# Decays for the chunks of a gated delta rule: spread over the partitions by TensorE instead of by a broadcast DMA, and masked by a second matmul instead of on GpSimd

## The chip, the cores and the metric

One Trainium2 chip, all 8 cores. Every core runs the same program on its own copy of the inputs and writes 256 of the 2048 rows of the output; no core waits for another. The metric is the device time in microseconds of the slowest core. The kernel before takes 906.22 us in the median of 3 runs (905.81 to 910.97).

## The reference, cut to what matters

A decoder block: RMS norm, one wide input projection, three token mixers (gated DeltaNet, differential attention, gated short convolution), gates, a branch projection, a merge, an output projection, a norm and the residual. Only the first mixer matters here. Its sequence is cut into chunks, and each chunk needs, for each of 4 heads, a matrix of decays built from the cumulated log decays g:

```python
g = jnp.cumsum(to_chunks(g), axis=-1)
decay = jnp.exp(jnp.where(tril, g[..., :, None] - g[..., None, :], -jnp.inf))
lower = jnp.where(strict, jnp.einsum('bhncd,bhnsd->bhncs', k_beta, k) * decay, 0.0)
unit_lower = lower + jnp.eye(GDN_CHUNK, dtype=lower.dtype)
sol = lax.linalg.triangular_solve(unit_lower, rhs, left_side=True, lower=True,
                                  unit_diagonal=True)
```

`lower` is the strictly lower part of the product of the chunk's keys with themselves, times beta and the decays. The kernel uses chunks of 128 rows: 16 chunks (TILES), 4 heads (H) of 128 features.

## The kernel before

**Layout.** Activations lie transposed, features on the 128 partitions. Every float32 product with a weight is made of three float32r matmuls (`mm3`, L952 to L954): high part times high part, high times low, low times high. A weight block of 128 columns comes in by a SyncE DMA (`w_full`), ScalarE rounds it to its high part (`wide_high`), GpSimd subtracts to get the low part (`wide_low`).

**Stages.** (1) The inputs are split and the first units of the full-sequence projection run. (2) The other full-sequence units: a unit is 128 output columns for all 2048 positions, in four blocks (`full_block`, 24 matmuls of 512 columns each). Units of kinds k and v are taken out of PSUM by VectorE (`take_block`), put through a causal convolution (`finish_unit`, four passes over 128x2048) and a Silu on ScalarE (`full_unit`), and stored in HBM (`kv_saved`). The small unit "ab" gives beta and g; between the units, VectorE, ScalarE and TensorE make small tables of it: cumulated decays `cum` (column per chunk and head), their transposed rows `cum_rows`, the exponentials `e_last` and `k_decay`, made by ScalarE after the last k/v unit. (3) The beats: the last 8 units (K and V of the attention), 32 blocks, called beats. Beside them the chunks are prepared and the lower matrices inverted. (4) The core's own columns and the serial chunk recurrence. (5) Attention. (6) Merge and output.

**The beats.** Every engine's queue is written out by hand as a loop over n = 0 to 31. Chunk c enters at beat n = c + 2 (GRAM_FROM). What each engine does of it, in the order of its queue:

- SyncE, `load_gram(c+1)` in beat c+2: waits until the key product two chunks back is made, loads the keys `kT` of chunk c+1 (L632); waits for GpSimd's sum two back and for the store of the lower matrix four back; then broadcasts that chunk's cumulated decays, 4 x 128 numbers, from HBM to all 128 partitions of `dec` (L636, 256 KB). Then it stores the turned keys of chunk c-1 (L640) and the lower matrix of chunk c-2 (L644).
- GpSimd, beat c+2: adds the causal mask to `dec` (L869): 1e30 where the decay must vanish, 0 elsewhere.
- TensorE, beat c+2: the block of the beat, then four transposes of the keys of chunk c into bank 5 (the turn, L1026), then the product of the keys of chunk c-1 with themselves (the key product, `heads`, L958).
- ScalarE, beat c+2: waits for the turn of chunk c (L1463), copies it out (`ktok_a`), squares it for the norms, takes the logarithm; then, for chunk c-1, the coefficients and the four exponentials of `dec` with the coefficients as bias (L1479), counted in `C["dec"]`; then its part of the beat's block.
- VectorE: `log_coef` for chunk c in beat c+3, `chunk_low` (key product times decays, L1900) in beat c+4, then takes the beat's block out of PSUM; from beat 13 on a sixth, from beat 20 on an eighth of the inverse of the 32x32 diagonal blocks of eight chunks (`inverse_rows`).

The wait of SyncE and its broadcast, and the mask:

```python
need(sp, C["cumM"], c - 1)
need(sp, low_st[c % 2], 16 * (c // 2 - 1))
sp.dma_start(dec[c % DECS][:, :, :], cum_rows[c].partition_broadcast(P)).then_inc(cumB_ld[c % 2], 16)
...
pool.wait_ge(cumB_ld[c % 2], 16 * (c // 2 + 1))
tt(dec[c % DECS][:, :, :], dec[c % DECS][:, :, :], per_head(mask_lo), ALU.add).then_inc(C["cumM"], 1)
```

**PSUM.** In the beats the blocks go round banks 0 to 4, the turn uses bank 5, the key products banks 6 and 7. Ahead of beat 0 TensorE waits for table step 9 of VectorE (`tab_v`), reached in unit 7. ScalarE's table steps are counted in `tab_a`: 1 to 5 in units 3 and 4, 6 and 7 by `e_last` and `k_decay` (L1451, L1452), which stand in its queue behind the Silu of the last v unit (L1400) and behind a table load.

Of the kernel before, what the change touches and what calls it, by code (L numbers as in the profile page):

```python
# [21 lines left out]
F32 = mybir.dt.float32  # L22
F32R = mybir.dt.float32r
ALU = mybir.AluOpType
# [66 lines left out]
FULL_BANKS, BEAT_BANKS = 7, 5  # L91
# [93 lines left out]
def build(nc, x_pieces, x_own, consts_in, vecs_in, w_full, w_ab_in, w_own, alibi_in, a_log, dt_bias, lam_vecs,  # L185
          norm_post, w_branch, w_out, out):
    with ExitStack() as ctx:
# [14 lines left out]
        class Room:  # L202
# [5 lines left out]
            def __call__(self, name, shape, dt=F32):  # L208
# [9 lines left out]
        keep = Room(BASE)  # L218
        consts = keep("consts", [P, 6, P])
        ident, ones, triu, mask_lo, mask_up, pair32 = [consts[:, n, :] for n in range(6)]  # L220
        vec = keep("vec", [P, VECS])
        diff_w = keep("diff_w", [P, 1])
        lam_in = keep("lam_in", [P, 4, QK_DIM])
        lam_s = keep("lam_s", [P, 4])
        neg_lam = keep("neg_lam", [P, 1])
        head_in = keep("head_in", [P, 2, H])
        tab = {n: keep("tab_" + n, [P, TILES * H]) for n in
               ("g", "cum", "ncum", "tot", "e_last", "k_decay", "lnb", "cumlnb", "ss", "lnss")}
        ab_cols = keep("ab_cols", [P, TILES, 4 * H])
        ab_sum = keep("ab_sum", [P, TILES, 2 * H])  # L230
        ab_exp = keep("ab_exp", [P, TILES, 2 * H])
        log_coef = keep("log_coef", [P, TILES, 2 * H])
        coef = keep("coef", [P, TILES, 2 * H])
        neg_coef = ab_exp[:, :, 0:H]
        cum_rows_sb = keep("cum_rows_sb", [TILES * H, P])
        w_ab = keep("w_ab", [P, KT, 4 * H], F32R)
        w_ab_raw = keep("w_ab_raw", [P, KT, 2 * H])
# [180 lines left out]
        cum_rows = dram("cum_rows", (TILES, H, P))  # L418
        low_all = dram("low_all", (TILES, H, P, P))
# [133 lines left out]
        def _(sp):  # L553
# [75 lines left out]
            def load_gram(c):  # L629

                need(sp, C["gram"], c - 1)
                sp.dma_start(kT[c % 2][:, :, :], kv_saved[0:H, :, c * P:(c + 1) * P].rearrange("u p r -> p u r")  # L632
                             ).then_inc(kT_ld[c % 2], 16)
                need(sp, C["cumM"], c - 1)
                need(sp, low_st[c % 2], 16 * (c // 2 - 1))
                sp.dma_start(dec[c % DECS][:, :, :], cum_rows[c].partition_broadcast(P)).then_inc(cumB_ld[c % 2], 16)  # L636
# [32 lines left out]
            sp.wait_ge(cum_stored, 16)  # L669
# [156 lines left out]
        def _(pool):  # L826
# [37 lines left out]
            for n, (u, rb) in enumerate(BEATS):  # L864
                c = n - GRAM_FROM
                if 0 <= c < TILES:

                    pool.wait_ge(cumB_ld[c % 2], 16 * (c // 2 + 1))
                    tt(dec[c % DECS][:, :, :], dec[c % DECS][:, :, :], per_head(mask_lo), ALU.add).then_inc(C["cumM"], 1)  # L869
# [79 lines left out]
        def _(pe):  # L949
# [65 lines left out]

            pe.wait_ge(tab_v, 9)
            for n, (u, rb) in enumerate(BEATS):
                full_block(u, rb)
# [290 lines left out]
        def _(act):  # L1309
# [117 lines left out]
            for u in range(BEAT_UNIT):  # L1427
# [10 lines left out]
                if u == AB + 5:  # L1438
                    act.wait_ge(tab_v, 9)
                    act.dma_start(cum_rows.rearrange("c h r -> (c h) r"), cum_rows_sb[:, :]).then_inc(cum_stored, 16)  # L1440
                full_unit(u)
# [10 lines left out]
            f(tab["k_decay"][:, :], tab["k_decay"][:, :], ACT.Exp).then_inc(tab_a, 1)  # L1452

# [6 lines left out]
            for n, (u, rb) in enumerate(BEATS):  # L1460
# [13 lines left out]
                if 0 <= c < TILES:  # L1474
                    act.wait_ge(C["logc"], c + 1)
                    f(coef[:, c, :], log_coef[:, c, :], ACT.Exp).then_inc(C["coef"], 1)
                    act.wait_ge(C["cumM"], c + 1)
                    for h in range(H):
                        last = f(dec[c % DECS][:, h, :], dec[c % DECS][:, h, :], ACT.Exp, scale=-1.0,  # L1479
                                 bias=log_coef[:, c, h:h + 1])  # L1480
# [226 lines left out]
        def _(dve):  # L1707
# [133 lines left out]
            def table_rows():  # L1841
                n = TILES * H
                dve.wait_ge(tab_mm, 3)
                dve.tensor_copy(cum_rows_sb[:, :], bank[7][0:n, 2 * n:2 * n + P]).then_inc(tab_v, 1)

# [390 lines left out]
```

## Time and profile before

| | |
|---|---|
| median of 3 runs | 906.22 us |
| span of the profiled execution (slowest core, 2) | 916.5 us; its cores 888.0 to 916.5 us |
| TensorE busy | 840.5 us, 92% |
| VectorE, ScalarE, GpSimd busy | 56%, 39%, 42% |
| time of the profiled execution beside its span | not listed; the span stands for it |
| broadcasts of `cum_rows` in the beats | 16 x 256 KB |

The span runs from the first to the last instruction of the slowest core. A busy share is an average over all stages; what a stage is bound by is read from its own stretch of the timeline and from the waits there. The granted clock of TensorE is given as a share of 2.4 GHz: 1.00 is 2.4 GHz, 0.50 is 1.2 GHz. TensorE's matmuls overlap in the rows, so the distance between starts, not the duration, gives their rate.

### The profile page before, as it was taken

Reading aid. Unit: us, or ns where it says so; the run is one execution under the profiler, and the core shown is the slowest. Engines: PE = TensorE matmul, PEld = TensorE weight load, DVE = VectorE, ACT = ScalarE, POOL = GpSimd, SP = SyncE. Lnnn points to the kernel's source line nnn. Section 1 sums busy time; section 2 is a strip of 40 time slices with the busy share of each in tenths; the row PEclk is TensorE's granted clock in tenths of the full one; section 3 lists DMA queues with packets and bytes.
Section 4 is the critical chain, followed back from the end, with each engine's and each line's share of the span. In section 5 each row is a group of like instructions: output and inputs, shape, how many; then the busy total and the mean of one; then the engine's idle time right before and its main releaser. Section 6 shows DMA issues by size and latency. Waiting matters only on the chain.

```text
span 916.5 us, 13716 instructions; the slowest of 8 cores (888.0 to 916.5 us)
## 1 busy us (share of the span) xinstructions
PE 840.5 (92%) x5193; PEld 730.7 (80%) x5193; DVE 510.9 (56%) x938; ACT 353.7 (39%) x671; POOL 386.7 (42%) x227
## 2 busy tenths in 40 slices
PE   3999999999987979989989999999996799999787
PEld 2765888888866857868979999989985699999776
DVE  6987538666211249769543354545515575563793
ACT  5762113111544545300322333324334456655742
POOL 3871111120432424111455666647645386634560
PEclk9999999999989989999989999989997799999999
DMA  7431112116698779451797767656688655817941
GB/s 209 138 115 69 69 69 69 69 70 115 143 179 194 203 203 260 109 168 58 192 259 177 188 183 217 179 138 171 215 192 247 186 134 172 224 42 218 314 152 47
DMA packets 113730, 145.72 MB, mean 159 GB/s; under 512 B 32192, under 2 KB 80512, under 8 KB 110208
## 3 DMA queue, kind: packets, MB, share of 16 engines
q1 hardware_dynamic: 104944, 121.73, 49.3%
q10 hardware_dynamic: 8720, 23.11, 8.8%
q8 instruction: 42, 0.69, 0.3%
q14 instruction: 24, 0.20, 0.1%
HBM read 108.08 MB, written 36.73 MB: 158 GB/s over the span
## 4 chain that ended last, share of the span: by engine, by line
PE 60%; DMA 19%; DVE 11%; SPq 4%; issue 2%; ACT 2%; POOL 1%; DVEq 0%; ACTq 0%
PE bank L952 14%; PE bank L954 13%; PE bank L953 13%; PE bank L958 8%; DMA low_all<-dec 7%; DMA gates<-gate_st 5%; DVE xT_lo L1712 4%; PE bank L1180 2%; DVE inv_prod L1709 2%; PE bank L1215 2%; PE bank L979 2%; DMA stage<-x_pieces 2%; PE bank L1201 2%; DVE s_buf L1712 1%; SPq L653 1%
## 5 line engine op out<-in xcount | busy, mean ns | idle before, releaser
L828 POOL TENSOR_TENSOR w_r<-w_slot,w_r 128x1024 fp32r<-128x1024 f32 (+1 forms) x69 | 179.8, 2606 | 250.0 <-ACT w_r L1311 247.2
L952 PE MATMUL bank<-xT_hi,w_r 128*128 128x512 f32 x512 | 208.6, 407 | 20.9 <-DVE xT_lo L1712 16.1
L953 PE MATMUL bank<-xT_lo,w_r 128*128 128x512 f32 x512 | 203.0, 397 | 0.0
L954 PE MATMUL bank<-xT_hi,w_r 128*128 128x512 f32 x512 | 202.9, 396 | 0.0
L952 PE MATMUL bank<-xo_hi,w_r 128*128 128x256 f32 (+1 forms) x448 | 133.6, 298 | 11.2 <-DVE gate_st L1709 9.3
L1311 ACT ACTIVATE w_r<-w_slot 128x1024 fp32r<-128x1024 f32 (+1 forms) x73 | 74.5, 1040 | 178.0 <-DMA w_slot<-w_full 95.6
L952 PEld LDWEIGHTS bank<-xT_hi,w_r 128*128 128x128 f32 x512 | 98.6, 193 | 47.5 <-DVE xT_lo L1712 12.0
L953 PE MATMUL bank<-xo_lo,w_r 128*128 128x256 f32 (+1 forms) x448 | 129.0, 288 | 0.0
L954 PE MATMUL bank<-xo_hi,w_r 128*128 128x256 f32 (+1 forms) x448 | 128.7, 287 | 0.0
L954 PEld LDWEIGHTS bank<-xT_hi,w_r 128*128 128x128 f32 x512 | 98.3, 192 | 21.2
L953 PEld LDWEIGHTS bank<-xT_lo,w_r 128*128 128x128 f32 x512 | 98.8, 193 | 20.2 <-issue 0.7
L952 PEld LDWEIGHTS bank<-xo_hi,w_r 128*128 128x128 f32 x448 | 87.5, 195 | 13.9 <-issue 10.3
L953 PEld LDWEIGHTS bank<-xo_lo,w_r 128*128 128x128 f32 x448 | 87.7, 196 | 0.6 <-issue 0.2
L954 PEld LDWEIGHTS bank<-xo_hi,w_r 128*128 128x128 f32 x448 | 87.6, 196 | 0.0
L1712 DVE SCALAR_TENSOR_TENSOR stage<-raw,vec,stage 128x2048 f32<-128x2048 f32 x24 | 64.5, 2688 | 0.9
L828 POOL TENSOR_TENSOR raw<-raw,stage 128x512 fp32r<-128x512 f32 x16 | 17.5, 1094 | 92.7 <-ACT stage L1311 92.7
L1709 DVE TENSOR_TENSOR inv_prod<-inv_Tt,inv_L 128x2 f32<-128x2 f32 (+45 forms) x122 | 46.4, 420 | 9.2 <-DMA inv_L<-low_all 9.1
L1709 DVE TENSOR_TENSOR state<-state_d,bank 128x512 f32<-128x512 f32 x15 | 10.3, 688 | 70.4 <-PE bank L958 70.3
L2068 DVE CUSTOM_DVE_ANT_0 s_buf<-bank,alibi 128x512 f32<-128x512 f32 x64 | 40.2, 669 | 16.7 <-PE bank L1180 16.4
L1712 DVE SCALAR_TENSOR_TENSOR xT_lo<-stage,vec,xT_hi 128x512 fp32r<-128x512 f32 x32 | 47.5, 1540 | 2.3 <-ACT xT_hi L1311 2.2
L828 POOL TENSOR_TENSOR pairM<-low,consts 128x512 f32<-128x512 f32 x16 | 20.8, 1302 | 65.9 <-DMA ktok<-ktok_all 65.9
L828 POOL TENSOR_TENSOR wb_lo<-wb_raw,wb_hi 128x512 fp32r<-128x512 f32 x24 | 36.9, 1570 | 21.8 <-ACT wb_hi L1311 21.8
(213 smaller groups left out, 1490.9 us busy)
## 6 DMA issues: line engine op xcount, KB each, us to landing
w_slot<-w_own SPq DMA_DIRECT2D x56, 512.0 KB, 4.7
kv_saved<-stage ACTq DMA_DIRECT2D x8, 1024.0 KB, 4.0
k_in<-k_parts SPq DMA_DIRECT2D x8, 1024.0 KB, 14.0
w_slot<-w_full SPq DMA_DIRECT2D x15, 512.0 KB, 4.6
stage<-x_pieces SPq DMA_DIRECT2D x6, 1024.0 KB, 5.9
wb_raw<-w_branch SPq DMA_DIRECT2D x24, 256.0 KB, 6.4
kT<-kv_saved SPq DMA_DIRECT2D x16, 256.0 KB, 5.8
dec<-cum_rows SPq DMA_DIRECT2D x16, 256.0 KB, 5.7
```

Of the source, the lines that this page charges most:

```text
L828: return pool.tensor_tensor(out_, a, b, op)
L952: pe.matmul(dst, lhs[0], rhs[0], start=first, stop=False)
L953: pe.matmul(dst, lhs[0], rhs[1], start=False, stop=False)
L954: return pe.matmul(dst, lhs[1], rhs[0], start=False, stop=last)
L958: last = pe.matmul(dst[:, h * P:(h + 1) * P], lhs[:, h, :], rhs[:, h, :], start=True, stop=True)
L979: last = pe.matmul(dst[0:4 * H, :], w_ab[:, k, :], x[:, k, cols], start=start, stop=stop)
L1180: last = pe.matmul(bank[n % SCORE_BANKS][:, 0:w], q_in[:, h, m, part, t * P:(t + 1) * P].bitcast(F32R), k_in[h % 2][:, m, g * R:g * R + w] ...
L1201: last = pe.transpose(dst[:, k * P:(k + 1) * P], s_buf[j % 2][:, 0, at:at + P], ident)
L1311: return act.activation(out_, in_, func, **kw)
L1709: return dve.tensor_tensor(out_, a, b, op)
L1712: return dve.scalar_tensor_tensor(out_, a, s, b, op0, op1)
L2068: dve.tensor_tensor_reduce(s_buf[p][:, m, g * R:g * R + w], bank[n % SCORE_BANKS][:, 0:w], alibi[:, t, g * R:g * R + w], 1.0, -3e38, ALU.a ...
```

## The change

The cumulated decays of a chunk are no longer broadcast by DMA. They are split in a high and a low float32r part (`cum_hi`, `cum_lo`, VectorE), stored in HBM as two rows per chunk (`cum_parts`), and loaded as two rows of 512 numbers on two partitions (`cum_row`, two buffers, 4 KB). TensorE multiplies them with two rows of ones, which puts their sum on all 128 partitions of a PSUM bank (`CUM_BANK`, 4), and adds the mask by a second matmul, identity times mask, into the same bank (`spread_cum`). ScalarE's four exponentials read that bank and write `dec`. GpSimd's mask is gone. The wait for the store of the lower matrix four back moves from SyncE to ScalarE, ahead of the exponentials. The beats' blocks go round four banks, not five. Three constants are rounded to float32r by ScalarE, behind `k_decay`, and TensorE waits for them ahead of beat 0. Some tables move in SBUF to make room.

```diff
-FULL_BANKS, BEAT_BANKS = 7, 5
+FULL_BANKS, BEAT_BANKS, CUM_BANK = 7, 4, 4
...
+        cum_row = [nc.alloc_sbuf_tensor_at(f"cum_row{n}", [P, R], F32, offset=CUM_AT + n * R * 4) for n in range(2)]
...
@@ sync, load_gram
                 need(sp, C["cumM"], c - 1)
-                need(sp, low_st[c % 2], 16 * (c // 2 - 1))
-                sp.dma_start(dec[c % DECS][:, :, :], cum_rows[c].partition_broadcast(P)).then_inc(cumB_ld[c % 2], 16)
+                sp.dma_start(cum_row[c % 2][0:2, :], cum_parts[:, c].rearrange("t h r -> t (h r)")
+                             ).then_inc(cumB_ld[c % 2], 16)
...
-            sp.wait_ge(cum_stored, 16)
+            sp.wait_ge(cum_stored, 48)
@@ gpsimd, beats
-                c = n - GRAM_FROM
-                if 0 <= c < TILES:
-
-                    pool.wait_ge(cumB_ld[c % 2], 16 * (c // 2 + 1))
-                    tt(dec[c % DECS][:, :, :], dec[c % DECS][:, :, :], per_head(mask_lo), ALU.add).then_inc(C["cumM"], 1)
@@ tensor
+            def spread_cum(c):
+
+                pe.wait_ge(cumB_ld[c % 2], 16 * (c // 2 + 1))
+                need(pe, C["dec"], c)
+                pe.matmul(bank[CUM_BANK][:, :], ones_r[0:2, :], cum_row[c % 2][0:2, :].bitcast(F32R), start=True,
+                          stop=False)
+                pe.matmul(bank[CUM_BANK][:, :], ident_r[:, :], per_head(mask_r[:, :]), start=False, stop=True
+                          ).then_inc(C["cumM"], 1)
+
             pe.wait_ge(tab_v, 9)
+            pe.wait_ge(tab_a, 10)
             for n, (u, rb) in enumerate(BEATS):
+                if 0 <= n - GRAM_FROM - 1 < TILES:
+                    if n == GRAM_FROM + 1:
+                        pe.wait_ge(evac, BLOCK_AT[BEATS[0]])
+                    spread_cum(n - GRAM_FROM - 1)
                 full_block(u, rb)
@@ scalar
                 if u == AB + 5:
-                    act.wait_ge(tab_v, 9)
+                    act.wait_ge(tab_v, 11)
                     act.dma_start(cum_rows.rearrange("c h r -> (c h) r"), cum_rows_sb[:, :]).then_inc(cum_stored, 16)
+                    for part, rows in enumerate((cum_hi, cum_lo)):
+                        act.dma_start(cum_parts[part].rearrange("c h r -> (c h) r"), rows[:, :].bitcast(F32)
+                                      ).then_inc(cum_stored, 16)
...
             f(tab["k_decay"][:, :], tab["k_decay"][:, :], ACT.Exp).then_inc(tab_a, 1)
+            act.wait_ge(tab_a, 7)
+            act.wait_ge(tab_v, 11)
+            for rounded, at in ((ident_r, 0), (ones_r, 1), (mask_r, 3)):
+                f(rounded[:, :], consts[:, at, :], ACT.Copy).then_inc(tab_a, 1)
...
                     act.wait_ge(C["cumM"], c + 1)
+                    need(act, low_st[c % 2], 16 * (c // 2 - 1))
                     for h in range(H):
-                        last = f(dec[c % DECS][:, h, :], dec[c % DECS][:, h, :], ACT.Exp, scale=-1.0,
+                        last = f(dec[c % DECS][:, h, :], hp(bank[CUM_BANK])[:, h, :], ACT.Exp, scale=-1.0,
                                  bias=log_coef[:, c, h:h + 1])
@@ vector, table_rows
+                dve.wait_ge(tab_v, 9)
+                dve.tensor_copy(cum_hi[:, :], cum_rows_sb[:, :]).then_inc(tab_v, 1)
+                dve.wait_ge(tab_v, 10)
+                tt(cum_lo[:, :], cum_rows_sb[:, :], cum_hi[:, :].bitcast(F32), ALU.subtract).then_inc(tab_v, 1)
```

## Rows read from the trace of the kernel before

**Rows 1.** The page, chain that ended last: shares by engine, then by line.

```profile
PE 60%; DMA 19%; DVE 11%; SPq 4%; issue 2%; ACT 2%; POOL 1%; DVEq 0%; ACTq 0%
PE bank L952 14%; PE bank L954 13%; PE bank L953 13%; PE bank L958 8%; DMA low_all<-dec 7%; DMA gates<-gate_st 5%; DVE xT_lo L1712 4%; PE bank L1180 2%; DVE inv_prod L1709 2%; PE bank L1215 2%; PE bank L979 2%; DMA stage<-x_pieces 2%; PE bank L1201 2%; DVE s_buf L1712 1%; SPq L653 1%
```

**Rows 2.** Timeline of core 2, turns of the keys: start us, duration us, [idle before]

```profile
236.37 0.60 PE L1026 MATMUL bank<-consts,kT 128*128 128x128 f32 x4
...
304.79 0.60 PE L1026 MATMUL bank<-consts,kT 128*128 128x128 f32 x4
311.60 0.60 PE L1026 MATMUL bank<-consts,kT 128*128 128x128 f32 x4
...
363.35 0.66 PE L1026 MATMUL bank<-consts,kT 128*128 128x128 f32 x4 [0.94 <-DMA kT<-kv_saved]
```

**Rows 3.** Waits of PE, 236 to 364 us (total, times, longest); DMA issues there (median to landing)

```profile
PE bank L1026 <- DMA kT<-kv_saved: 13.2, 7, 4.3
...
ktok_all<-ktok_a SPq DMA_DIRECT2D x15, 256.0 KB, 5.8
kT<-kv_saved SPq DMA_DIRECT2D x14, 256.0 KB, 5.8
```

**Rows 4.** Timeline of core 2 around the first beat: TensorE, then ScalarE

```profile
219.82 0.39 PE L954 MATMUL bank<-xT_hi,w_r 128*128 128x512 f32 x1
220.05 0.39 PE L952 MATMUL bank<-xT_hi,w_r 128*128 128x512 f32 x1
...
233.22 0.24 ACT L1311 ACTIVATE tab_k_decay<-tab_k_decay 128x64 f32<-128x64 f32 x1
```

**Rows 5.** The tile dec: ns min/median/max, first and last start; who waited (us, times)

```profile
L828 POOL TENSOR_TENSOR dec<-dec,consts x16: 1271/1292/1698, 240.6 to 364.0; 128x512 f32<-128x512 f32 x16
...
  POOL dec L828: 17.5, 9
```

**Rows 6.** Timeline of core 7: a turn, a square, the next block, the exponentials

```profile
239.40 0.60 PE L1026 MATMUL bank<-consts,kT 128*128 128x128 f32 x4
...
240.65 0.47 PE L952 MATMUL bank<-xT_hi,w_r 128*128 128x512 f32 x1
240.66 0.26 ACT L1311 ACTIVATE bank<-bank 128x128 f32<-128x128 f32 x1
...
242.21 1.27 ACT L1311 ACTIVATE dec<-dec,log_coef 128x128 f32<-128x128 f32 x4
```

**Rows 7.** Timeline rows with waits; windows behind each (clock before DMA share)

```profile
694.85 0.55 PE L952 MATMUL bank<-xo_hi,w_r 128*128 128x256 f32 x1 [9.30 <-DVE gate_st L1709]
694.80:699.40 4.60, 4.55 (x21) 4.58 (x22) 3.31 (x5) 3.21 (x4) 2.89 (x2) 0.50 0.75 249
...
328.05 0.66 PE L1026 MATMUL bank<-consts,kT 128*128 128x128 f32 x4 [2.45 <-DMA kT<-kv_saved]
328.40:331.40 3.00, 3.00 (x20) 2.66 (x19) 1.04 (x3) 0.00 (x0) 0.78 (x1) 1.00 0.67 124
...
288.95 0.66 PE L1026 MATMUL bank<-consts,kT 128*128 128x128 f32 x4 [2.49 <-DMA kT<-kv_saved]
289.60:293.00 3.40, 3.40 (x14) 3.01 (x13) 0.23 (x2) 2.61 (x13) 1.79 (x2) 0.50 0.78 185
```

**Rows 8.** Timeline of core 2: first inverse, last key product, last decay product

```profile
336.22 0.16 DVE L1709 TENSOR_TENSOR inv_prod<-inv_Tt,inv_L 128x1 f32<-128x1 f32 x1 [6.53 <-DMA inv_L<-low_all]
...
370.21 1.05 PE L958 MATMUL bank<-kT 128*128 128x128 f32 x8
...
382.11 0.69 DVE L1709 TENSOR_TENSOR dec<-bank,dec 128x512 f32<-128x512 f32 x1 [0.21 <-DVE inv_Tt L1891]
```

**Rows 9.** Spans and clocks of two cores; core 7's turns, first and last start

```profile
core 2: 916.5 us, clock 0.964
core 7: 895.1 us, clock 0.974
...
L1026 PE MATMUL bank<-consts,kT x64: 270/273/421, 233.5 to 347.3; 128*128 128x128 f32 x64
```

More of the change, by code:

```diff
@@ L218, in build @@
         keep = Room(BASE)
+        CONSTS_AT = keep.at
         consts = keep("consts", [P, 6, P])
         ident, ones, triu, mask_lo, mask_up, pair32 = [consts[:, n, :] for n in range(6)]
+        ident_r, mask_r = [nc.alloc_sbuf_tensor_at(n, [P, P], F32R, offset=CONSTS_AT + at * P * 4)
+                           for n, at in (("ident_r", 2), ("mask_r", 3))]
         vec = keep("vec", [P, VECS])
         diff_w = keep("diff_w", [P, 1])
+        CUM_AT = keep.at
         lam_in = keep("lam_in", [P, 4, QK_DIM])
+        ab_cols = keep("ab_cols", [P, TILES, 4 * H])
+        ab_sum = keep("ab_sum", [P, TILES, 2 * H])
+        cum_rows_sb = keep("cum_rows_sb", [TILES * H, P])
+        w_ab = keep("w_ab", [P, KT, 4 * H], F32R)
+        w_ab_raw = keep("w_ab_raw", [P, KT, 2 * H])
+        keep.at = CUM_AT + 2 * R * 4
+        cum_row = [nc.alloc_sbuf_tensor_at(f"cum_row{n}", [P, R], F32, offset=CUM_AT + n * R * 4) for n in range(2)]
         lam_s = keep("lam_s", [P, 4])
@@ L226, in build @@
         head_in = keep("head_in", [P, 2, H])
+        ones_r = nc.alloc_sbuf_tensor_at("ones_r", [P, P], F32R, offset=keep.at)
         tab = {n: keep("tab_" + n, [P, TILES * H]) for n in
-               ("g", "cum", "ncum", "tot", "e_last", "k_decay", "lnb", "cumlnb", "ss", "lnss")}
-        ab_cols = keep("ab_cols", [P, TILES, 4 * H])
-        ab_sum = keep("ab_sum", [P, TILES, 2 * H])
+               ("g", "tot", "cum", "ncum", "e_last", "k_decay", "lnb", "cumlnb", "ss", "lnss")}
         ab_exp = keep("ab_exp", [P, TILES, 2 * H])
+        PARTS_AT = keep.at
         log_coef = keep("log_coef", [P, TILES, 2 * H])
         coef = keep("coef", [P, TILES, 2 * H])
+        cum_hi = nc.alloc_sbuf_tensor_at("cum_hi", [TILES * H, P], F32R, offset=PARTS_AT)
+        cum_lo = nc.alloc_sbuf_tensor_at("cum_lo", [TILES * H, P], F32R, offset=PARTS_AT + P * 4)
         neg_coef = ab_exp[:, :, 0:H]
-        cum_rows_sb = keep("cum_rows_sb", [TILES * H, P])
-        w_ab = keep("w_ab", [P, KT, 4 * H], F32R)
-        w_ab_raw = keep("w_ab_raw", [P, KT, 2 * H])
         rs_own = keep("rs_own", [P, R])
@@ L418, in build @@
         cum_rows = dram("cum_rows", (TILES, H, P))
+        cum_parts = dram("cum_parts", (2, TILES, H, P))
         low_all = dram("low_all", (TILES, H, P, P))
```

## The prediction

> **What bounds the kernel now.** I read the page first, its chain of work that ended last: 60% TensorE and 19% DMA [rows 1]. So anything that puts TensorE to waiting is paid for, unless it already waits there. The changed lines belong to one stage, the 32 beats of K and V blocks; in beats 2 to 18 the chunks' decay matrices are made beside them. I number chunks by c: in beat n TensorE turns the keys of chunk n-2 and multiplies the keys of chunk n-3.
>
> The timeline of that stage gives the beat's floor: from one turn to the next, undisturbed, 311.60 - 304.79 = 6.81 us [rows 2]; a 512-column matmul is issued every 0.23 us (219.82, 220.05) [rows 4]. The 16 turns run from 236.37 to 363.35 us, 126.98 us for 15 intervals; the first has no key product and takes 5.9, so the floor is 5.9 + 14 x 6.81 = 101.2, and 25.8 us are lost [rows 2]. The waits name the half of it, 13.2 us for the key loads [rows 3]; the rest is a wait for ScalarE's squares and half clock behind the longest waits. The stage before is TensorE without a gap, and beat 0 starts at 220.05, the moment the last block of the unit before is done [rows 4].
>
> The chain blames the stores of the decay matrices (low_all, 7%) [rows 1]: SyncE issues the broadcast load only when the last such store has landed. Nobody but GpSimd waited for that load, 17.5 us, and GpSimd's sum has slack [rows 5].
>
> **The change part by part**, as a sum on core 2.
>
> *The new wait ahead of beat 0.* TensorE now asks for tab_a 10, three counts past the last one there is today. ScalarE raises 6 and 7 with e_last and k_decay, which stand in its queue behind the last convolution's Silu. The second of them starts at 233.22 and is done at 233.46 [rows 4]. The three copies of 128x128 behind them are not in the trace; the nearest rows are 0.26 us (bank to bank) and 0.32 us (four decay exponentials in 1.27) [rows 6], so about 0.9 us: 234.4. TensorE would be there at 220.05. Cost 14.4 us. All of TensorE's queue is behind it; VectorE and ScalarE have nothing to work ahead on, as they consume its blocks. After an idle of 9.30 us elsewhere, 4.6 us of work ran at clock 0.50, that is 1.2 GHz [rows 7]; half of it is lost, 2.3 us. Together **+16.7**. From below, nothing can hide the wait.
>
> *The matmuls.* Sixteen pairs of 512 columns at 0.23: **+7.3**. Two rows of weights save nothing in columns; the same rate is the nearest row.
>
> *The wait inside each beat.* There is one bank for the spread decays, so spread_cum(c) waits until ScalarE has taken chunk c-1 (dec at c). Spread_cum(c) is the first thing in beat c+3; ScalarE takes chunk c-1 in its beat c+2, after the turn of chunk c, which is nearly the last thing in TensorE's beat c+2. So TensorE turns the keys, multiplies, and then stands until ScalarE has copied the keys, squared them, taken the logarithm, and done the four exponentials. On core 7, where ScalarE waited for nothing but the turn, this is 239.40 (turn) to 242.21 + 1.27 = 243.48, or 4.08 us, and TensorE's next block began at 240.65, 1.25 after the turn [rows 6]. With 0.05 for the semaphore, an estimate, each stall is 4.08 + 0.05 - 1.25 = 2.88 us. Reading PSUM could shorten each exponential to the 0.26 of the squares, and the chain before it may run a little tighter: bounds 2.4 and 2.9, and I take 2.88, the row of the same instruction. Chunks 1 to 15 pay it: **+43.2**. The period becomes 6.81 + 0.45 + 2.88 = 10.14 us.
>
> *What goes.* At 10.14 us a beat, key loads of 5.8 us and key stores of 5.8 us [rows 3] have landed before they are asked for, also because SyncE no longer stands behind the low_all store before it issues the key store. All 25.8 us go: **-25.8**. Sixteen 256 KB broadcasts become 4 KB, and GpSimd's 16 sums of 1.29 us vanish [rows 5]; worth nothing beyond this, as nobody waits for them. The store wait that moves to ScalarE's queue is for a chunk four back, landed three beats ago: nothing. In the table stage, ScalarE's two extra DMA issues and VectorE's two small operations stand where both wait for TensorE's blocks, and SyncE's first load waits for the second-last convolution anyway: nothing. Four banks in place of five leave VectorE three blocks of slack: nothing.
>
> *Given back by VectorE.* The last decay product ends the stage: it is 382.11 for a key product at 370.21, because VectorE's first inverse, from 336.22 on, kept it full [rows 8]. Those 45.9 us hold five beats' other work of 1.9 each and six groups, so a group is 6.1 us. At 10.1 us a beat VectorE keeps up, and the product comes one group and an evacuation after the last block, about 6.8 us late instead of 11.9: **-5.1**. Behind it the order is serial: store, inverse loads, the weights for beat 24, for which TensorE waits, the second inverse. The shift goes to the end whole.
>
> *The clock.* Each stall leaves TensorE idle some 2.65 us. Two waits for keys at the same line, of 2.45 us on core 2 and of 2.49 on core 0: after the first the clock stood at 1.00, after the second it was 0.50 for 3.4 us [rows 7], which costs half of that, 1.7. Half of 15 stalls at 1.7: **+12.8**. With none it is 0, with all 25.5.
>
> The Trainium skill ("TensorE: Matmul & The Clock Gate", section on psum-queue depth-cycling) says that idling between groups of matmuls often enough makes the clock swing, at a cost in throughput. It speaks against this change; taken for every stall it is the first rival below, taken for none the sum is 12.8 lower.
>
> Sum: 16.7 + 7.3 + 43.2 - 25.8 - 5.1 + 12.8 = **+49.1 us**. The profiled execution's span is that of core 2, 916.5 us, 10.3 over the median of 906.22 [rows 9]. Core 2 lost more here than others: core 7's last turn is at 347.3 [rows 9], 16 us earlier. Such a core slips by more, up to that 16, but ends at 895.1 now and so not later than core 2. I put the sum on the median: 906.2 + 49.1 = **955**.
>
> **The rivals.**
> *The clock falls after every stall.* Same waits, 25.5 in place of 12.8: **968**. For: stall after stall of the length at which it is a toss in rows 7. Against: one of the two kept full speed.
> *Only the first wait binds.* If ScalarE finished with the previous chunk within 1.25 us of the turn, beats would be 7.26 us. Then turn 11 comes at 236.4 + 16.7 + 6.35 + 72.6 = 332.1 where it is 328.05, VectorE's full inverse ends near 382 as now, and other cores slip a few us: **910**. Against it: the 4.08 us.
> *Faster.* The mechanism is the release of the DMA rings: with the broadcasts gone and SyncE not held, the key loads land in time. It decides only if neither semaphore wait does, that is if tab_a 10 is there by 220.05 and each dec count within 1.25 us of a turn. Then turn 11 comes at 236.37 + 6.35 + 72.6 = 315.3, 12.8 us early, and VectorE's inverse with it: **893**. For it: the 25.8 us; against it: 233.22 for the count before those it needs [rows 4].
> That the change does not do what it says I see no room for; both matmuls and both waits are in the queue.
>
> **How the numbers follow.** Forecast 0.61 (range of its own 940 to 965), clock after every stall 0.27, only the first wait 0.08, faster 0.04. The predicted time is the forecast's, 955 us. Its bounds: stalls of 2.4 take 7 off, no halving 12.8; the higher case with some loss more ends at 974. 934 to 974 leaves out the two low cases (0.12) and some 0.06 at the ends. About 1% is what a measurement of this kernel tells from no change: 910 lies within it. Faster 0.03, within 1% 0.06 (the 0.01 left of the faster case, 0.05 of the first-wait case), slower 0.91.
>
> **What would show it.** In the profile after: TensorE's first block of the beats waits some 14 us for ScalarE; the first spread matmul of beats 4 to 18 waits 2.5 to 3 us for ScalarE's exponentials; turns 10.1 us apart, 11.8 where the clock halved; no waits for key loads; all cores closer together when the inverse starts. It is wrong if the turns are under 8 us apart, or if beat 0 starts before 230, or if time returns in the chunk stage behind it.

## The result: 970 us, slower by 6.9%

| | before | after |
|---|---|---|
| median of the runs, us | 906.01 (902.86 to 910.97, 4 runs) | 970.26 (965.72 to 972.44, 4 runs) |
| ratio to before | | 1.0686, 95% interval 1.0633 to 1.0739 |
| profiled execution: time, span of its slowest core | not listed, 916.5 us | 965.7, 963.9 us |
| median of the eight cores' spans | 896.5 us | 956.9 us |

The time is slower, as forecast, and inside the stated range of 934 to 974. The point, 955, was 15 us low, and 970 lies outside the 940 to 965 that the prediction gave its forecast by itself. The ratios leave disturbed executions out and the medians beside them don't, so the two can differ by some tenths of a per cent, and the profiles of experiments 5 and 6 are of executions that were left out. From the page of the changed kernel, its span and the chain that ended last, by engine and by line:

```profile
span 963.9 us, 13789 instructions; the slowest of 8 cores (947.3 to 963.9 us)
...
PE 70%; DMA 11%; ACT 6%; DVE 5%; issue 3%; SPq 3%; POOL 1%; POOLq 0%; DVEq 0%; ACTq 0%
PE bank L958 17%; PE bank L959 16%; PE bank L960 16%; PE bank L964 7%; DMA gates<-gate_st 4%; DMA stage<-x_pieces 2%; PE bank L1235 2%; DVE xT_lo L1740 2%; PE bank L1200 2%; ACT bank L1331 2%; PE bank L1221 2%; PE bank L985 2%; ACT dec L1331 2%; DVE s_buf L1740 1%; SPq L732 1%
```

Against [rows 1] the stores of the decays (7%) have left the chain, and ScalarE, 2% before, stands in it with 6%. That is the shape of the change: a DMA out of the way, an engine in it. TensorE's waits from 215 to 430 us on core 0 say how much (engine and line, waited for: us in total, times, longest):

```profile
PE bank L1026 <- ACT dec L1331: 42.0, 15, 5.8
PE bank L958 <- issue: 14.1, 1, 14.1
```

L1026 is the first spread matmul, L958 the first matmul of a block. No wait for key loads is left (13.2 us in [rows 3]); such a load now lands in 3.1 us (the medians of the cores are 2.8 to 3.2), where it was 5.8 on core 2 and 4.5 to 5.8 over the cores.

**The first wait**, timeline of core 0, the answer to [rows 4]:

```profile
232.77 0.24 ACT L1331 ACTIVATE tab_k_decay<-tab_k_decay 128x64 f32<-128x64 f32 x1
...
233.45 0.29 ACT L1331 ACTIVATE mask_r<-consts 128x128 fp32r<-128x128 f32 x1
233.84 0.76 PE L958 MATMUL bank<-xT_hi,w_r 128*128 128x512 f32 x1 [14.07 <-issue]
```

TensorE had been done at 219.8 and starts 0.1 us behind the last of the three new copies. That the page names "issue" as releaser hides a wait on a semaphore of ScalarE: the copies just before it are the evidence.

**One stall inside a beat**, core 0, the answer to [rows 6]:

```profile
279.55 0.60 PE L1046 MATMUL bank<-consts,kT 128*128 128x128 f32 x4
...
280.19 0.60 ACT L1331 ACTIVATE ktok_a<-bank 128x512 f32<-128x512 f32 x1 [6.46 <-PE bank L1046]
...
282.06 0.30 ACT L1331 ACTIVATE tab_lnss<-tab_ss,vec 128x4 f32<-128x4 f32 x1
...
282.36 1.12 ACT L1331 ACTIVATE dec<-bank,log_coef 128x128 f32<-128x128 f32 x4
...
283.63 0.46 PE L1026 MATMUL bank<-cum_row,ones_r 2*128 2x512 f32 x1 [2.59 <-ACT dec L1331]
284.02 0.50 PE L1028 MATMUL bank<-mask_r,ident_r 128*128 128x512 f32 x1
...
284.36 0.39 PE L958 MATMUL bank<-xT_hi,w_r 128*128 128x512 f32 x1
...
289.83 0.60 PE L1046 MATMUL bank<-consts,kT 128*128 128x128 f32 x4
```

Turn, the keys' copy, four squares, logarithm, coefficient, exponentials, and only then TensorE's next instruction: 283.63 - 279.55 = 4.08 us in which it works 1.5. ScalarE itself sat idle for 6.46 us until the turn came. Each of the two engines waits for the other once a beat, and the period is 4.08 + 0.73 (the pair) + 5.47 (the block) = 10.28 us. On every core at least 14 of the 15 waits are 2.58 to 2.61 us.

**Where the 60 us are.** Medians over the eight cores, from their timelines:

| us | first turn | last turn | last key product | last decay product | time |
|---|---|---|---|---|---|
| before | 236.0 | 352.8 | 359.7 | 370.1 | 906.0 |
| after | 251.9 | 413.9 | 425.0 | 430.5 | 970.3 |

The last decay product moved by 60.4, the median span also by 60.4: nothing came back in the chunk stage and nothing more was lost there. The last key product is the mark to divide by, since the fifteenth stall stands between the last turn and it. So 15.9 us arise ahead of the first turn, 49.4 between it and the last key product, and 5.0 return behind that. Timeline of core 2, last key product and last decay product, the answer to [rows 8]:

```profile
417.66 1.05 PE L964 MATMUL bank<-kT 128*128 128x128 f32 x8
...
423.15 0.69 DVE L1737 TENSOR_TENSOR dec<-bank,dec 128x512 f32<-128x512 f32 x1 [0.21 <-DVE inv_Tt L1923]
```

The medians of the times differ by 64.3 us, 3.9 more than the positions: the profiled execution of the changed kernel, 965.7, is the quickest of its four.

### The profile page after: what moved, and what is told of

Its sections match the earlier page's. It is cut to its first block, busy times and chain, and to the rows that moved or that the text cites. A ratio compares the mean times of both kernels' runs of the same rounds, so it can differ in the third digit from the quotient of the medians.

```text
span 963.9 us, 13789 instructions; the slowest of 8 cores (947.3 to 963.9 us)
## 1 busy us (share of the span) xinstructions
PE 855.8 (89%) x5225; PEld 738.9 (77%) x5225; DVE 496.6 (52%) x940; ACT 350.2 (36%) x674; POOL 364.5 (38%) x211
## 4 chain that ended last, share of the span: by engine, by line
PE 70%; DMA 11%; ACT 6%; DVE 5%; issue 3%; SPq 3%; POOL 1%; POOLq 0%; DVEq 0%; ACTq 0%
PE bank L958 17%; PE bank L959 16%; PE bank L960 16%; PE bank L964 7%; DMA gates<-gate_st 4%; DMA stage<-x_pieces 2%; PE bank L1235 2%; DVE xT_lo L1740 2%; PE bank L1200 2%; ACT bank L1331 2%; PE bank L1221 2%; PE bank L985 2%; ACT dec L1331 2%; DVE s_buf L1740 1%; SPq L732 1%
## 5 line engine op out<-in xcount | busy, mean ns | idle before, releaser
L958 PE MATMUL bank<-xT_hi,w_r 128*128 128x512 f32 x512 | 210.3, 411 | 28.1 <-issue 14.1
L960 PE MATMUL bank<-xT_hi,w_r 128*128 128x512 f32 x512 | 206.1, 402 | 0.0
L959 PE MATMUL bank<-xT_lo,w_r 128*128 128x512 f32 x512 | 206.0, 402 | 0.0
L958 PEld LDWEIGHTS bank<-xT_hi,w_r 128*128 128x128 f32 x512 | 100.7, 197 | 56.1 <-issue 23.2
L958 PE MATMUL bank<-xo_hi,w_r 128*128 128x256 f32 (+1 forms) x448 | 131.8, 294 | 10.6 <-DVE gate_st L1737 9.4
L960 PE MATMUL bank<-xo_hi,w_r 128*128 128x256 f32 (+1 forms) x448 | 126.9, 283 | 0.0
L960 PEld LDWEIGHTS bank<-xT_hi,w_r 128*128 128x128 f32 x512 | 100.0, 195 | 22.0
L958 PEld LDWEIGHTS bank<-xo_hi,w_r 128*128 128x128 f32 x448 | 85.7, 191 | 13.5 <-issue 10.4
L960 PEld LDWEIGHTS bank<-xo_hi,w_r 128*128 128x128 f32 x448 | 85.7, 191 | 0.0
L1737 DVE TENSOR_TENSOR raw<-bank,rs_pre 128x512 f32<-128x512 f32 (+1 forms) x39 | 26.0, 684 | 98.3 <-PE bank L960 86.0
L1331 ACT ACTIVATE ktok_a<-bank 128x512 f32<-128x512 f32 x16 | 9.6, 597 | 110.1 <-PE bank L1046 100.4
L1740 DVE SCALAR_TENSOR_TENSOR xT_lo<-stage,vec,xT_hi 128x512 fp32r<-128x512 f32 x32 | 43.2, 1404 | 5.7 <-ACT xT_hi L1331 5.5
```

The source lines that it names most:

```text
L958: pe.matmul(dst, lhs[0], rhs[0], start=first, stop=False)
L959: pe.matmul(dst, lhs[0], rhs[1], start=False, stop=False)
L960: return pe.matmul(dst, lhs[1], rhs[0], start=False, stop=last)
L1331: return act.activation(out_, in_, func, **kw)
L1737: return dve.tensor_tensor(out_, a, b, op)
L1740: return dve.scalar_tensor_tensor(out_, a, s, b, op0, op1)
```

## The experiments

Theory A is the prediction's: two waits of TensorE for ScalarE, independent of each other, and a price of two matmuls. Experiments 1 to 3 take the waits away, 4 and 5 put them into the kernel before, 6 asks what had delayed the key loads, 7 prices the two-row matmul, 9 removes the stall in a second way, and 8, 10, 11 and 12 follow a wait that nobody had forecast. Positions are medians over the cores.

| run | first turn | last turn | last product | time, us | ratio to before, 95% |
|---|---|---|---|---|---|
| 1 late spread | 251.0 | 366.5 | 380.5 | 916.7 | 1.0153 (1.0087 to 1.0218) |
| 2 late table | 235.7 | 396.0 | 411.7 | 951.4 | 1.0530 (1.0456 to 1.0605) |
| 3 both | 234.6 | 350.4 | 364.6 | 898.6 | 0.9949 (0.9915 to 0.9983) |
| 4 before + first wait | 251.9 | 365.6 | 383.9 | 917.0 | 1.0158 (1.0093 to 1.0223) |
| 5 before + wait per beat | 236.4 | 400.7 | 415.9 | 956.4 | 1.0513 (1.0429 to 1.0597) |
| 6 before, queue freed | 235.4 | 353.1 | 369.5 | 912.1 | 1.0011 (0.9961 to 1.0061) |
| 7 both, 128 rows | 235.6 | 345.8 | 361.2 | 897.4 | 0.9908 (0.9872 to 0.9944) |
| 8 the same, loads first | 235.4 | 348.6 | 361.8 | 898.9 | 0.9910 (0.9879 to 0.9942) |
| 9 two banks | 237.1 | 351.9 | 367.2 | 900.3 | 0.9928 (0.9898 to 0.9958) |
| 10 seventh, late inverse | 237.1 | 347.3 | 364.4 | 905.7 | 0.9975 (0.9937 to 1.0014) |
| 11 after, store first | 252.5 | 413.8 | 429.5 | 963.6 | 1.0604 (1.0549 to 1.0659) |
| 12 seventh, store first | 236.0 | 345.8 | 364.3 | 898.0 | 0.9898 (0.9865 to 0.9931) |

### 1. The spread matmuls behind the block

```diff
                         pe.wait_ge(evac, BLOCK_AT[BEATS[0]])
-                    spread_cum(n - GRAM_FROM - 1)
                 full_block(u, rb)
+                    spread_cum(n - GRAM_FROM - 1)
```

> The changed kernel with the two spread matmuls and their waits put behind the beat's block instead of ahead of it; nothing else. Theory A (the wait for ScalarE's exponentials, 2.6 us idle in 15 beats, is what costs): the exponentials are done some 5 us before the matmuls are reached, the 15 waits vanish, turns stand about 7.3 us apart instead of 10.3, and some 45 us go: about 924 us. Theory B (the stalls hide key loads, which become the bound when beats are short): turns 8.0 to 8.5 us apart with waits for key loads, about 935 us. Theory C (VectorE's inverse sets the end of the stage whatever TensorE does): under 30 us are gained, above 940 us.

53.6 us less than the changed kernel. Turns stand 7.65 us apart on every core; of the 15 stalls one is left (core 0):

```profile
PE bank L958 <- issue: 14.1, 1, 14.1
PE bank L1026 <- ACT dec L1331: 1.5, 1, 1.5
```

So the stalls, with the half clock behind them, are worth some 50 us (53.6 by the medians, 48 by the ratios), and the order of two instructions in TensorE's queue decides over all of it: the matmuls and the bank are the same.

### 2. The first wait at the first spread matmul

```diff
             pe.wait_ge(tab_v, 9)
-            pe.wait_ge(tab_a, 10)
...
                         pe.wait_ge(evac, BLOCK_AT[BEATS[0]])
+                        pe.wait_ge(tab_a, 10)
```

> The changed kernel with the wait for the rounded constants moved from ahead of beat 0 to ahead of the first spread matmul in beat 3; nothing else. Theory A (the wait ahead of beat 0 goes to the end whole, with the half clock behind it): TensorE runs through into beat 0, 14.1 us of idle and some 2 to 3 us of half clock go, about 954 us. Rival (the engines behind catch part of it up, since VectorE's convolution still holds the first blocks of the beats back): 6 to 10 us are gained, 960 to 964 us.

18.9 us less; the first turn is back at 235.7. The copies are wanted three beats later than they were asked for. The stalls stayed at 2.58.

### 3. Both

> The changed kernel with both moves: spread matmuls behind the block, constants asked for in beat 3. Theory A (the two waits are all that the change costs; what is left is 7.3 us of matmuls against freed DMA rings): within 1% of the kernel before, about 905 us, turns 7.3 us apart, no waits for key loads. Rival (freed rings give more than the matmuls take, since the kernel before loses 12 to 26 us in this stage): about 895 us. Other rival (SyncE's queue or VectorE's inverse holds the stage as before): 910 us or more.

898.6, the first version that is faster than the kernel before, by 0.5% (0.2 to 0.9%). The parts add up: against this run the first wait alone costs 18.1 us (experiment 1), the stalls alone 52.8 (experiment 2), both 71.7 in the changed kernel, where the sum is 70.9 (by the ratios, which allow for another set of runs, 2.0 and 5.8 points for 7.4, a gap within their intervals). What the change brings when it waits for nothing is small, since the beat of 7.65 us is 0.84 longer than the floor of 6.81 and eats 12.6 of the 16 us that the late key loads cost.

### 4. The first wait in the kernel before

```diff
             pe.wait_ge(tab_v, 9)
+            pe.wait_ge(tab_a, 7)
             for n, (u, rb) in enumerate(BEATS):
```

> The kernel before with one wait added: TensorE waits for table step 7 of ScalarE ahead of beat 0; nothing else. Theory A (that wait alone costs its whole idle time and the clock): some 13.5 us of idle and 2.5 us of half clock, 922 us. Rival (the DMA queues and SyncE, which run ahead during the wait, give part back in the first beats): 8 to 11 us, 914 to 917 us.

+12 us (1.6% by the ratio), at the upper edge of the rival's range. TensorE waited 13.3 us and the first turn came 15.9 late, the last only 12.8: the key loads were late less often (2.9 to 11.9 us of waits by core, 6.0 to 13.9 before), and less half clock stood between the turns (median 3.4 us, 8.5 before). In a kernel that already waits behind it, a wait is worth less than its length.

### 5. The wait of each beat in the kernel before

```diff
             for n, (u, rb) in enumerate(BEATS):
+                if 0 <= n - GRAM_FROM - 1 < TILES:
+                    need(pe, C["dec"], n - GRAM_FROM - 1)
                 full_block(u, rb)
```

> The kernel before with one wait added in each of beats 4 to 18: ahead of the block TensorE waits until ScalarE has taken the exponentials of the chunk before; broadcast, mask on GpSimd and all else as before. The same wait cost 54 us in the changed kernel (970 against 917 us without it). Theory A (the wait costs by itself, and hides the 10 to 15 us of key-load waits the kernel before has): turns some 9.9 us apart, about 945 us. Rival (SyncE still holds each key store behind the low_all store, so ScalarE starts late and the stall is longer than 2.6 us): turns 11 us or more apart, 960 us or more.

Without a spread matmul or a bank, the wait alone costs some 48 us (5.1% by the ratio). The turns are 9.7 us apart where the clock is full (9.9 expected), but 11.2 in the median, since half clock stood in 31 to 72 us of these beats, by core, against 14 to 27 in the changed kernel. So the clock took more than twice as much here, behind stalls of about the same length (40.5 us in 15 waits on core 0). TensorE waits for no key load on any core, though the broadcasts are all still there; a load lands in 2.9 us on core 0 (4.9 before):

```profile
kT<-kv_saved SPq DMA_DIRECT2D x14, 256.0 KB, 2.9
```

### 6. Are the key loads late because SyncE stands in a wait?

The broadcast load, and the waits for sum and store ahead of it, go behind the beat's two stores in SyncE's queue.

```diff
                 need(sp, C["gram"], c - 1)
                 sp.dma_start(kT[c % 2][:, :, :], ...).then_inc(kT_ld[c % 2], 16)
+
+            def load_decays(c):
                 need(sp, C["cumM"], c - 1)
                 need(sp, low_st[c % 2], 16 * (c // 2 - 1))
                 sp.dma_start(dec[c % DECS][:, :, :], cum_rows[c].partition_broadcast(P))...
...
                     store_low(c - 2)
+                if 0 < c + 1 < TILES:
+                    load_decays(c + 1)
```

> The kernel before with the broadcast of the decays and its two waits moved behind the two stores in SyncE's queue; the same bytes, the same GpSimd mask. Theory A (what the change frees is SyncE's queue: stores no longer wait for the landing of the store before): the waits for keys and key stores shrink, 893 to 898 us. Theory B (it is the 256 KB of the broadcast in the DMA rings): within 3 us of the kernel before, 902 to 908 us.

No difference. SyncE's waits on core 0 from 236 to 364 us, first before, then here:

```profile
SPq L197 <- DMA low_all<-dec: 21.1, 9, 5.5
```

```profile
SPq L197 <- DMA low_all<-dec: 3.9, 1, 3.9
```

The queue is free of the wait and TensorE still waits for keys, 8.3 to 22.6 us by core. The prediction's words "SyncE no longer stands behind the low_all store" name a wait that held up nothing that TensorE needed. What remains is the traffic, and it counts only while the beats are short. With the sixteen broadcasts of 256 KB a key load lands in 4.5 to 5.8 us before and in 4.7 to 5.8 here, medians of the cores at beats of some 7 to 8 us; with them at beats of 11 us it lands in 2.8 to 3.7 (experiment 5); without them in 3.1 to 3.7 at 7.65 us a beat (experiment 3) and in 3.4 to 4.7 at 7.27 (experiment 7). So either the longer beat or the missing broadcasts would have removed nearly all waits for key loads of the kernel before. Through what the broadcasts slow the other transfers was not tried.

### 7. The two-row matmul over 128 rows

The third experiment with both row tiles cleared once by GpSimd and the first spread matmul over all 128 partitions.

```diff
-                pe.matmul(bank[CUM_BANK][:, :], ones_r[0:2, :], cum_row[c % 2][0:2, :].bitcast(F32R), start=True,
+                pe.matmul(bank[CUM_BANK][:, :], ones_r[:, :], cum_row[c % 2][:, :].bitcast(F32R), start=True,
```

> The changed kernel with spread matmuls behind the block and constants asked for in beat 3, and the first spread matmul over all 128 rows (126 of them zeros, set once by GpSimd) instead of two. There a pair takes 0.85 us of TensorE with two rows, turns 7.65 us apart. Theory A (weights of two rows can't be loaded ahead of running matmuls, and that is the 0.4 us over two ordinary matmuls): turns 7.26 us apart, 6 us less than the same kernel with two rows, 892 us. Rival (the gap comes from the switch between banks or from the mask's repeated read): turns still 7.65 us apart, 898 us.

The turns went from 7.65 to 7.27 us. Timeline of the third experiment's core 0, TensorE and its weight loads (PEld), at the end of a block:

```profile
249.00 0.39 PE L960 MATMUL bank<-xT_hi,w_r 128*128 128x512 f32 x1
249.31 0.18 PEld L1026 LDWEIGHTS bank<-cum_row,ones_r 2*128 2x128 f32 x1 [0.35 <-issue]
249.31 0.50 PE L1026 MATMUL bank<-cum_row,ones_r 2*128 2x512 f32 x1
249.74 0.19 PEld L1028 LDWEIGHTS bank<-mask_r,ident_r 128*128 128x128 f32 x1 [0.25 <-issue]
```

and of the seventh's:

```profile
256.36 0.39 PE L971 MATMUL bank<-xT_hi,w_r 128*128 128x512 f32 x1
256.36 0.19 PEld L1037 LDWEIGHTS bank<-cum_row,ones_r 128*128 128x128 f32 x1
256.59 0.39 PE L1037 MATMUL bank<-cum_row,ones_r 128*128 128x512 f32 x1
256.59 0.19 PEld L1039 LDWEIGHTS bank<-mask_r,ident_r 128*128 128x128 f32 x1
256.82 0.39 PE L1039 MATMUL bank<-mask_r,ident_r 128*128 128x512 f32 x1
```

With 128 rows each weight load begins together with the matmul ahead of it (256.36, 256.36) and is hidden. The load of two rows takes the same 0.18 us, but starts only 0.31 behind that matmul, and the full load after it is not early either. So a pair costs 0.84 us with two rows and 0.46 with 128. The Trainium skill ("TensorE: Matmul & The Clock Gate", section "LDWEIGHTS (loading the stationary operand)") gives the load's time by its columns, not its rows; the 0.18 beside the 0.19 agrees. Taken as the whole price it gives the 0.45 of the prediction; the trace says that what changed is the overlap.

898.6 against 897.4 us is no difference; by their ratios, from two chips, it would be 0.4%. The last key product to the last decay product takes 8.0 us in the median here and 6.6 in the third experiment: with TensorE quicker, VectorE's inverse holds the decay product more.

### 8. The inverse's loads ahead of the beat's key load

In the seventh, TensorE waited 1.3 to 4.3 us at the spread matmul of beat 14, and I took that for VectorE waiting on the first inverse's loads.

```diff
+                if c == BATCH + 2:
+                    load_blocks(0)
                 if 0 < c + 1 < TILES:
                     load_gram(c + 1)
-                if c == BATCH + 2:
-                    load_blocks(0)
```

> The kernel with 128 rows, spread matmuls behind the block and constants in beat 3, and the first inverse's loads issued ahead of beat 12's key load instead of behind it. Theory A (in beat 13 VectorE stands for these loads, log_coef stands behind it, ScalarE and the spread matmul behind that, 0.6 to 2.1 us of TensorE and the half clock after it, and VectorE's inverse ends the stage): loads 2 to 2.5 us earlier, 3 us less than the same kernel without this move, about 889 us. Rival (key loads behind the four issues come late instead, or the store of the lower matrix is what the loads wait for): no gain, 892 us.

898.9 us, no gain. The wait left that place and came back one engine on. TensorE's only wait on core 0:

```profile
PE bank L1057 <- DMA kT<-kv_saved: 3.8, 1, 3.8
```

The four loads take 3.7 to 6.7 us of issuing in SyncE's queue, by core, and what is queued behind them is late: here the key load.

### 9. Two banks for the spreads, three for the beats

The second experiment, with the spread matmuls still ahead of the block.

```diff
-FULL_BANKS, BEAT_BANKS, CUM_BANK = 7, 4, 4
+FULL_BANKS, BEAT_BANKS, CUM_BANKS = 7, 3, (3, 4)
...
-                need(pe, C["dec"], c)
-                pe.matmul(bank[CUM_BANK][:, :], ...
+                need(pe, C["dec"], c - 1)
+                pe.matmul(bank[CUM_BANKS[c % 2]][:, :], ...
```

> The first wait stands at the first spread matmul, as in the second experiment (951.4 us), the spread matmuls stay ahead of the block, and the beats have three banks of their own while the spreads take two in turn. The matmul now waits only for the exponentials of the beat before last. Theory A (the stalls of 2.58 us are TensorE waiting for ScalarE to read the one bank): they go, the turns stand 7.6 to 7.7 us apart, 15 x 2.58 = 39 us and the half clock behind it leave, and the time is near that of the third experiment, 899 (894 to 905). Rival: with three beat banks instead of four TensorE waits for VectorE's copies out of them, a wait of under 1 us in a beat, and the time is 905 to 918. Second rival: the order of the spread and the block costs by itself; the turns stay 10 us apart and the time stays near 950.

900.3 us, 51 less than the second. No spread matmul waits any more, at 7.65 us a turn; there is no half clock from the first turn to the last on any core, and three beat banks were enough. That is the cleanest proof of the cause: the place of the matmuls was harmless, one bank between writer and reader was not.

### 10. The seventh, with the first inverse one beat later on VectorE

```diff
-INV_FROM, INV_BEATS = (13, 20), (6, 8)
+INV_FROM, INV_BEATS = (14, 20), (6, 8)
```

> The seventh experiment with the second inverse started two beats later on VectorE, so that the wait for its loads, 4.3 us at the spread of beat 14 there, finds them landed. Theory A: that wait goes and the time falls by 2 to 4 us below the seventh's, to 893 to 896. Rival: the second inverse then ends later, the first w_own product with it, and the time is the same or up to 8 us longer (897 to 905).

(The edit moves the first inverse by one beat, not the second by two as the expectation has it.) The rival: 905.7, the last product 3.2 us later. The wait at beat 14 stayed, 1.2 to 2.4 us on the eight cores, so VectorE was not its cause. In the seventh's own trace ScalarE's copy of that beat's keys starts late, at 326.32, and its releaser is a key store; I had overlooked that row. Experiments 11 and 12 follow it.

### 11. The changed kernel, the beat's stores ahead of the inverse's loads

In the changed kernel beat 14's stall was 3.6 to 5.8 us on seven cores. On core 0, with SyncE's queue ahead of it:

```profile
353.86 4.26 SPq L664 DMA_DIRECT2D inv_L<-low_all  x4
358.16 3.88 SPq L651 DMA_DIRECT2D ktok_all<-ktok_a  x1
...
365.57 0.60 ACT L1331 ACTIVATE ktok_a<-bank 128x512 f32<-128x512 f32 x1 [9.66 <-DMA ktok_all<-ktok_a]
...
369.01 0.76 PE L1026 MATMUL bank<-cum_row,ones_r 2*128 2x512 f32 x1 [5.81 <-ACT dec L1331]
```

ScalarE copies the turned keys at 365.57 for a turn at 361.70, 3.87 behind it where 0.64 is usual: 3.23 late, and 5.81 - 2.58 = 3.23. On core 3 it is 1.17 and 1.18. It waited for a key store to leave its buffer, and that store stood behind the inverse's four loads.

```diff
-                if c == BATCH + 2:
-                    load_blocks(0)
                 if 0 <= c - 1 < TILES:
                     store_ktok(c - 1)
                 if 0 <= c - 2 < TILES:
                     store_low(c - 2)
+                if c == BATCH + 2:
+                    load_blocks(0)
```

> The changed kernel, with the four loads of the first inverse issued behind the key store and the decay store of that beat in SyncE's queue, instead of ahead of them. Theory A: the long stall at beat 14 (3.6 to 5.8 us on seven of the eight cores, where the others are 2.58) is ScalarE waiting for a key store that SyncE could issue only behind those four loads (4.26 us of issues on core 0). Then beat 14's stall is 2.58 us like the others, the last turn comes some 1 to 3 us earlier, up to 5 where half clock followed, and the time is 1 to 5 us below the 970.3 of the changed kernel. Rival: VectorE waits for the inverse's loads there and holds ScalarE; then the stall stays, or grows by the 0.8 us by which the loads are issued later.

All 15 stalls of all eight cores are 2.58 to 2.60 us now. The stall is explained; its worth can't be read from the time. The median last turn hardly moved (413.8), since more half clock followed the equal stalls here (median 22 us a core, 0 to 27, where it was 19), and the intervals of the two ratios, 1.0604 and 1.0686, overlap.

### 12. The same order in the seventh

> The seventh experiment (897.35 us) with the same order in SyncE's queue as the eleventh. Theory A: its wait at beat 14 (1.3 to 4.35 us) goes, no key load is late in its place as in the eighth, the turns stay 7.27 us apart through the inverse's start, the median of the last turns comes 2 to 4 us earlier than 345.8, and the time is the same as the seventh's or up to 3 us shorter (894 to 898), since VectorE's inverse and not TensorE sets the last decay product. Rival: the inverse's loads land late instead, VectorE stands, and the last decay product is no earlier than the seventh's 361.2.

Between the two. The wait at beat 14 went, and a new one stands a beat later, 0.8 to 1.3 us on seven cores. The inverse's loads come late for VectorE; VectorE's first product on core 0:

```profile
318.70 0.96 DVE L1748 TENSOR_TENSOR inv_prod<-inv_Tt,inv_L 128x1 f32<-128x1 f32 x1 [3.93 <-DMA inv_L<-low_all]
```

The last product is at 364.3, 3.1 later than in the seventh, and the time the same, 898.0 for 897.4. Of the orders tried, each makes one of three things late: the keys, their store or the inverse.

## Why the prediction was right, and where it missed

*The first wait*, +16.7 forecast. The wait was 14.07 us for 14.4, and the half clock behind it 2.1 for 2.3 (4.3 us of work at clock 0.51 in the window 233.8 to 238.1). The first turn moved by 15.9. Right.

*The stall*, 2.88 forecast by which the period grows, 4.08 - 1.25 = 2.83 measured; as idle time 2.65 forecast, 2.58 measured. The chain from turn to spread was 4.08 us for 4.13: the exponentials took 1.12 from PSUM, not 1.27, and what lies between ScalarE's end and TensorE's start took 0.15, not 0.05. Right.

*The pair of matmuls*, 0.45 forecast. It takes 0.73 behind a stall and 0.84 in a stream. **The nearest row was of 128 rows, and "two rows of weights save nothing" was the wrong side to look at: they cost.** Here it is small, as the stall hides one of the loads: the period was 10.28 us for 10.14. Where no stall stands it would have been 6 us off.

*The clock*, 12.8 forecast, half of 15 stalls. Between the first turn and the last key product half clock stood in 13.7 to 27.3 us, by core, median 22.2. What it costs can be read in experiment 11, where the stalls are all equal: that stretch took 160.9 us on the core without half clock and 173.6 to 173.8 on those with 27.3, a little under half of it. At that rate, an estimate, 10 us were lost in the median and 13 on the core with most. Near in size. The same stretch behind the same stall of 2.58 us, on core 0 and then on core 3 (its length; busy PE, PEld, DVE, ACT, POOL; clock, DMA share, GB/s):

```profile
264.00:267.40 3.40, 3.40 (x16) 2.81 (x16) 0.00 (x0) 0.00 (x0) 0.64 (x1) 1.00 0.83 216
264.00:267.40 3.40, 3.40 (x10) 2.64 (x9) 0.00 (x0) 0.00 (x0) 0.02 (x1) 0.53 0.71 277
```

16 matmuls at 2.4 GHz on the one, 10 on the other as it falls to 1.2 GHz. Experiment 2, with the same stalls, had 3.4 to 41.0 us of half clock a core; experiment 11 none on core 3. The Trainium skill ("TensorE: Matmul & The Clock Gate", "A second HAM failure mode: psum-queue depth-cycling") says that small idle spells between groups make the clock swing; the trace agrees that it can, and shows equal spells on the same instruction of the same kernel with and without it. The rival of half clock after every stall, 968, had nearly the measured time for the wrong reason: of its 51 us of half clock a quarter to a half was there. It is this rival that stretches the stated range to 974; the range of the forecast by itself ends at 965. That 970 is inside is in that part luck.

*What goes*, -25.8. **This is the step that failed.** All losses did go, and no key load is late any more; experiment 5 shows that the longer beat is enough for that, as the prediction had it. But 25.8 us were the losses of core 2 in an execution whose span alone, 916.5, is above every listed run of before (910.97 at most), and the sum was then put on the median. The eight cores lost 12.3 to 25.8 there, median 16 (from the last turn less the first turn less the floor of 101.2). The prediction had core 7's 16 us earlier turn before it and said that such a core slips by more; it then argued that this core would not end later than core 2 did. In the changed kernel no core kept that advantage, all eight are paced by the same stall, and what still parts them is mostly half clock: the spread of the last turns is 9.4 us for 16.4 before, but 15.8 in experiment 11, so that the cores come closer together is not shown beyond this one execution. So the typical core, and not the slowest one, had to be moved. That is 9.8 us of the 15.

*Given back by VectorE*, -5.1: 11.9 us from the last key product to the last decay product were to become 6.8. They became 5.5 on every core, 7.8 to 13.0 before; on core 2 that is -6.4, and by the medians of the two positions -5.0. Right.

*Missed*: the key store behind the inverse's four loads, 1 to 3.2 us at beat 14 on seven of eight cores. The kernel before has the same queue: there the four loads take 4.4 to 6.2 us to issue, and the turns of beats 13 and 14 are 9.5 to 12.6 us apart on all eight cores.

*That the shift goes to the end whole*: 60.4 at the last decay product, 60.4 in the span. Right.

With -16 in place of -25.8 the prediction's own terms give 16.7 + 7.3 + 43.2 - 16 - 5.1 + 12.8 = 58.9, where the positions moved by 60.4. The last 3.9 us of the 15 lie between the profiled executions and the medians of the times, and no term of the prediction stands for them.

*The rivals.* Only the first wait (910): experiment 1 is that case, 916.7; its turns are 7.65 us apart and not 7.26, by the pair of matmuls, which is the 6 us. Faster by the release of the rings (893): experiments 3 and 7 show it at 897 to 899, once neither wait binds, which is what the prediction made its condition.

## What to carry to other kernels

When an operand moves from a DMA to a matmul, ask who reads the bank and in which beat. One bank between a writer at the head of a beat and a reader at the end of the one before ties both engines into one chain; a second bank, or the writer behind the block, removes 50 us here at no cost. A semaphore of another engine should be awaited by the first instruction that needs its data, not ahead of the loop: 19 us. And a saving read off the slowest core of one execution belongs to that core; for the median, take the saving over all cores, above all where the change makes them alike.

## What the runs showed of the hardware

- A matmul of 2 rows of weights between matmuls of 128 rows breaks the early loading of weights for itself and for the next one, 0.84 us a pair for 0.46. Padded with zeros to 128 rows it is faster.
- Equal stalls of 2.58 us are followed by the full clock or by half of it: in experiment 11 one core had no half clock behind 15 stalls, three had 27 us. Only an expected share can be forecast, and as the time is that of the slowest core, the unlucky one counts.
- Four loads of 128 KB in pieces of 32 numbers took 4.26 us to issue on core 0 of the changed kernel (3.0 to 4.3 over the cores), and the key store behind them 3.88 (0.9 to 3.9), where a key load's issue took 0.36 just before: SyncE's own queue can be the bottleneck of a beat.
- A broadcast of 256 KB in each beat of some 7 to 8 us goes with key loads that land in 4.5 to 5.8 us (medians of the cores); in beats of 11 us they land in 2.8 to 3.7 beside the same broadcasts, and without broadcasts in 3.1 to 3.7 at 7.65 us a beat. It is how densely they come that shows, not that they are there.
